# Modulation slices weighted on VectorE, the last expert's rows added from SBUF, and row pairs added by GpSimd, in a one-core transformer layer

### What is the reference?

```python
def adaln(cvec, w_mod, b_mod):
    m = jax.nn.silu(cvec) @ w_mod + b_mod          # 6 * 1024 values
    return jnp.split(m[:, None, :], 6, axis=-1)
...
    sh1, sc1, g1, sh2, sc2, g2 = adaln(cvec, w_mod, b_mod)
    h = rmsnorm(x, norm1_g) * (1 + sc1) + sh1
    q, k, v, bg, cg, xin = project(h, w_in)        # attention and a gated short convolution
...
    x = x + g1 * mixed
    h2 = rmsnorm(x, norm2_g) * (1 + sc2) + sh2
    x = x + g2 * hier_moe(h2, ...)                 # 32 experts, 2 of them for each token
    return x, k, v
...
    a = (jax.nn.silu(jnp.einsum('td,edf->tef', t, w_gate))
         * jnp.einsum('td,edf->tef', t, w_up) * gates[:, :, None])
    y = jnp.einsum('tef,efd->td', a, w_down)
...
y_sample = rmsnorm(ys, final_g)
```

### What was edited?

- The eight later slices of `w_mod` are loaded in halves. VectorE multiplies each of the eight 512-wide rows of a slice by the conditioning vector's column and adds it up (`add_rows`: 16 operations of 128x512 a slice, for the two vectors). TensorE then only adds over the partitions, with a matrix of ones, once for two slices (`pair_sum`, four places). GpSimd's fold has two additions less. The rotary tables have a tile of their own and are loaded earlier.
- The last expert (`HELD` = 31) scatters nothing. Its slots of `y_rows` are zeroed at the start of the expert stage; its 128 rows stay in SBUF as two f32r parts, and TensorE adds them into each token tile with a 0/1 matrix that VectorE makes from the token numbers. Expert 30's product with `w_down` is moved between the two halves of expert 31's first products, and its output ahead of expert 31's on VectorE.
- The tiles of the end go in the order 4, 5, 0, 1, 8, 6, 2, 3, 7, each loaded when its place in SBUF and the scatters of experts 0 to 30 are done. GpSimd adds the two rows for five tiles, VectorE for one, TensorE for three. TensorE gets three extra matmuls ahead of the sums, ScalarE an extra Sqrt.

Left out of the diff: allocation, semaphores, the bias's load into `mods`, the fold's last operations and the loops over `ORDER` of the stores and the norm.

```diff
-                    def later_slice(m):
+                    def slice_half(m, h):
                         if m == 0:
                             sp.wait_ge(s_gemv, 3)
                         else:
-                            sp.wait_ge(s_gemv2, m)
-                        sp.dma_start(wm[:], a["w_mod"][m + 4]).then_inc(s_wmb, 16)
+                            sp.wait_ge(s_acc, 16 * (m - 1) + 8 * h + 8)
+                        sp.dma_start(wm[:, 4 * h:4 * h + 4, :],
+                                     a["w_mod"][m + 4][:, 4 * h:4 * h + 4, :]
+                                     ).then_inc(s_wmh[h], 16)
...
                     for n in range(4, IN_CHUNKS):
-                        if n - 3 < NEXTRA:
-                            later_slice(n - 3)
                         chunk(n)
-                        if n == 12:
-                            sp.wait_ge(s_gemv2, NEXTRA)
+                        for m, h in HALVES_AT.get(n, []):
+                            if m:
+                                slice_half(m, h)
+                        if n == 8:
...
+                    pool.wait_ge(s_modp2, PAIRS)
+                    for b in range(2):
+                        for c in range(2):
+                            row = 32 * (2 * b + c)
+                            pool.dma_start(
+                                mod_parts[c:c + 1, :].rearrange("a (p b n) -> b a p n", b=2, n=512)[b],
+                                mods[row:row + 1, 0:2 * D].rearrange("a (p n) -> a p n", n=512)
+                            ).then_inc(s_parts, 16)
+                    pool.wait_ge(s_parts, 64)
...
+            HALVES_AT = {n: [(m, 0), (m, 1)] for m, n in enumerate([3, 4, 6, 7, 9, 10, 12])}
+            HALVES_AT |= {13: [(7, 0)], 14: [(7, 1)]}
...
-                    def keep_slice(m):
-                        dve.wait_ge(s_gemv2, m + 1)
-                        dst = mods[:, m * 512:m * 512 + 512]
+                    def keep_pair(p):
+                        dve.wait_ge(s_gemv2, p + 1)
+                        dst = mods[:, p * 512:p * 512 + 512]
                         dve.tensor_tensor(dst, PS[:, 6, :], dst, ALU.add).then_inc(s_modp2, 1)
+
+                    added = [0]
+
+                    def add_rows(m, h):
+                        dve.wait_ge(s_wmh[h], 16 * (m + 1))
+                        for k in range(4 * h, 4 * h + 4):
+                            for c in range(2):
+                                o = sums_of[m // 2 % 2][:, 2 * (m % 2) + c, :]
+                                by = c_pad[:, k, c:c + 1]
+                                if k == 0:
+                                    dve.tensor_scalar(o, wm[:, 0, :], by, None, ALU.mult
+                                                      ).then_inc(s_acc, 1)
+                                else:
+                                    dve.wait_ge(s_acc, added[0] - 1)
+                                    dve.scalar_tensor_tensor(o, wm[:, k, :], by, o, ALU.mult, ALU.add
+                                                             ).then_inc(s_acc, 1)
+                                added[0] += 1
...
-                        if n - 2 < NEXTRA:
-                            keep_slice(n - 2)
+                        if n - 2 in PAIR_AT:
+                            keep_pair(PAIR_AT.index(n - 2))
+                        for m, h in HALVES_AT.get(n, []):
+                            add_rows(m, h)
...
+                    keep_pair(2)
+                    add_rows(6, 0)
+                    add_rows(6, 1)
                     low(14)
+                    add_rows(7, 0)
...
+                    add_rows(7, 1)
...
+                    keep_pair(3)
...
-                    def slice_sum(m):
-                        pe.wait_ge(s_wmb, 16 * (m + 1))
-                        if m:
-                            pe.wait_ge(s_modp2, m)
-                        for k in range(KD):
-                            j = k % 4
-                            last = pe.matmul(PS[32 * j:32 * j + 32, 6, :], c_pad[:, k, :],
-                                             wm[:, k, :], start=k < 4, stop=k >= 4)
+                    def pair_sum(p):
+                        pe.wait_ge(s_acc, 32 * (p + 1))
+                        if p:
+                            pe.wait_ge(s_modp2, p)
+                        for j in range(4):
+                            last = pe.matmul(PS[32 * j:32 * j + 32, 6, :], ones[:, 0:32],
+                                             sums_of[p % 2][:, j, :], start=True, stop=True)
                         last.then_inc(s_gemv2, 1)
...
-                        if n - 1 < NEXTRA:
-                            slice_sum(n - 1)
+                        if n in PAIR_AT:
+                            pair_sum(PAIR_AT.index(n))
...
+                            if n == 16 and k == 1:
+                                pe.wait_ge(s_rope, 2)
+                                pair_sum(3)
+                            if n == 16 and k == 5:
+                                pe.wait_ge(s_modp2, 4)
...
+        HELD = NE - 1
+        ORDER = [4, 5, 0, 1, 8, 6, 2, 3, 7]
+        DVE_SUM = ORDER[1]
+        POOL_SUMS = ORDER[2:7]
...
+            def held_rows(t):
+
+                return xT_lo[:, 1, t, :] if t < KD else xT_hi[:, 1, 0, :]
...
+                    sp.wait_ge(s_zero, 16)
                     for b in range(2):
-                        sp.wait_ge(s_out[b], 16 * NE // 2)
-                    for t in range(NT):
+                        sp.wait_ge(s_out[b], 16 * (NE // 2 - b))
+                    for t in ORDER:
+                        if t < 6:
+                            sp.wait_ge(s_gu, 2 * (NE - [2, 1, 3][t // 2] + 1))
+                        else:
+                            sp.wait_ge(s_down, NE - [2, 1, 3][t - 6] + 1)
...
+                    pool.memset(yrows[:, 1, :], 0.0).then_inc(s_yclear, 1)
+                    pool.wait_ge(s_yclear, 1)
+                    pool.indirect_dma_start(
+                        out=y_rows, out_offset=bass.IndirectOffsetOnAxis(
+                            tab[:, HELD:HELD + 1].bitcast(U32), 0),
+                        in_=yrows[:, 1, :], in_offset=None, bounds_check=TOPK * T - 1,
+                        oob_is_err=False).then_inc(s_zero, 16)
...
-                    scatter(NE - 1)
...
+                    for t in POOL_SUMS:
+                        pool.wait_ge(s_yt[t], 16)
+                        pool.tensor_tensor(yt[:, t, 0, :], yt[:, t, 0, :], yt[:, t, 1, :],
+                                           ALU.add).then_inc(s_psum, 1)
...
+                    act.wait_ge(s_y, HELD + 1)
+                    act.activation(held_hi, yrows[:, HELD % 2, :], ACT.Copy).then_inc(s_yhi, 1)
...
+                    act.activation(fss[:, 0, 1:2], eps_col[:], ACT.Sqrt)
+                    act.wait_ge(s_out[0], 16 * NE // 2)
+                    act.wait_ge(s_ylo, 1)
+                    for i, t in enumerate(ORDER):
+                        act.wait_ge(s_x3, i + 1)
...
+                        if n == HELD:
+                            blend(n - 1)
+                            out(n - 1)
                         product(n)
                         if n + 2 < NE:
                             xlow(n + 2)
-                        if n >= 1:
+                        if 1 <= n < HELD:
                             blend(n - 1)
-                    out(NE - 2)
                     blend(NE - 1)
+                    dve.tensor_copy(held_id[:], tabg[:, HELD:HELD + 1]).then_inc(s_heldid, 1)
+                    dve.wait_ge(s_heldid, 1)
+                    for t in range(NT):
+                        dve.scalar_tensor_tensor(
+                            held_rows(t), slot_id[:], float(t * P),
+                            held_id[:].to_broadcast([P, P]), ALU.add, ALU.is_equal
+                            ).then_inc(s_heldhot, 1)
                     out(NE - 1)
+                    dve.wait_ge(s_yhi, 1)
+                    dve.tensor_tensor(held_lo, yrows[:, HELD % 2, :], raw(held_hi),
+                                      ALU.subtract).then_inc(s_ylo, 1)
...
-                    def combine(t):
-                        x, first = yt[:, t, 0, :].rearrange("p (k n) -> p k n", k=KD), None
-                        if t in DVE_SUMS:
-                            dve.wait_ge(s_yt[t], 16)
-                            dve.tensor_tensor(yt[:, t, 0, :], yt[:, t, 0, :], yt[:, t, 1, :],
-                                              ALU.add).then_inc(s_dsum, 1)
-                            dve.wait_ge(s_dsum, DVE_SUMS.index(t) + 1)
-                            first = x
-                        else:
-                            dve.wait_ge(s_sum, PE_SUMS.index(t) + 1)
-                            first = PS[:, 2 * (t % 4):2 * (t % 4) + 2, :].rearrange(
-                                "p a (k n) -> p (a k) n", n=P)
-                        dve.tensor_tensor(x, first, cat[:, :, t * P:(t + 1) * P], ALU.add
```

(190 more changed lines are left out.)

4 lines of the change are left out of this document (1 added, 3 removed).

### What does the profiler show before the change?

How to read it: one execution, slowest core, us unless ns; L and a number is a source line. 1 busy time by engine, 2 the same in 40 slices (tenths; PEclk the granted TensorE clock), 3 DMA queues, 4 the chain that set the end, 5 groups by cost and what they waited for, 6 DMA issues and landing times. The chain is left out here.

```text
span 953.7 us, 12069 instructions
## 1 busy us (share of the span) xinstructions
PE 899.6 (94%) x4643; PEld 685.2 (72%) x4643; DVE 582.6 (61%) x809; ACT 395.5 (41%) x599; POOL 170.1 (18%) x120
## 2 busy tenths in 40 slices
PE   4899999999998999979999978999999999999946
PEld 3779889999995555568888856677677676776612
DVE  5543223232236666525787866988888878888428
ACT  5541210111114666524355436545555555455014
POOL 0010000300003920011011111333233233232100
PEclk9999999999999999989999989999999999999978
DMA  9635536311200300052122179999999999997277
GB/s 371 272 119 199 195 136 229 113 35 37 70 23 23 110 2 2 1 191 89 51 83 67 71 281 384 365 377 362 375 364 357 358 373 362 363 373 302 76 307 303
DMA packets 38836, 194.81 MB, mean 204 GB/s; under 512 B 9901, under 2 KB 10957, under 8 KB 22893
## 3 DMA queue, kind: packets, MB, share of 16 engines
q1 hardware_dynamic: 29272, 174.82, 48.9%
q0 software_dynamic: 9504, 19.19, 5.4%
HBM read 182.15 MB, written 26.51 MB: 219 GB/s over the span
## 5 line engine op out<-in xcount | busy, mean ns | idle before, releaser
L2064 DVE TENSOR_TENSOR gu_lo<-w_gu,gu_hi 128x2048 fp32r<-128x2048 f32 x62 | 141.7, 2287 | 48.1 <-ACT gu_hi L1980 48.0
L901 PE MATMUL PS<-h_hi,w_hi 128*128 128x384 f32 (+1 forms) x432 | 150.1, 347 | 3.4 <-DVE h_lo L655 2.8
L903 PE MATMUL PS<-h_lo,w_hi 128*128 128x384 f32 (+1 forms) x432 | 146.8, 340 | 0.0
L905 PE MATMUL PS<-h_hi,w_lo 128*128 128x384 f32 (+1 forms) x432 | 146.2, 339 | 0.0
L1980 ACT ACTIVATE gu_hi<-w_gu 128x2048 fp32r<-128x2048 f32 x62 | 118.2, 1908 | 8.3 <-DMA w_gu<-in_w_gu 8.0
L2235 PE MATMUL PS<-gu_hi,xT_hi 128*128 128x512 f32 x256 | 115.9, 453 | 1.2 <-DVE xT_lo L2117 1.2
L2270 PE MATMUL PS<-w_d,aT 128*128 128x512 f32 x256 | 115.2, 593 | 1.2 <-DVE yrows L2092 1.2
L1929 POOL DMA_INDIRECT y_rows<-yrows,tab x32 | 69.4, 2168 | 214.8 <-DVE yrows L2092 214.8
L2237 PE MATMUL PS<-gu_hi,xT_lo 128*128 128x512 f32 x256 | 101.0, 394 | 0.0
L2236 PE MATMUL PS<-gu_lo,xT_hi 128*128 128x512 f32 x256 | 100.7, 393 | 0.0
L901 PEld LDWEIGHTS PS<-h_hi,w_hi 128*128 128x128 f32 x432 | 81.9, 189 | 13.4 <-issue 12.1
(11 more groups left out here) (234 smaller groups left out, 1408.6 us busy)
## 6 DMA issues: line engine op xcount, KB each, us to landing
w_gu<-in_w_gu SPq DMA_DIRECT2D x64, 1024.0 KB, 10.9
w_d<-in_w_down SPq DMA_DIRECT2D x32, 1024.0 KB
wm<-in_w_mod SPq DMA_DIRECT2D x10, 2048.0 KB, 8.1
w_raw<-in_w_in SPq DMA_DIRECT2D x18, 512.0 KB, 8.6
yt<-y_rows SPq DMA_DIRECT2D x9, 1024.0 KB, 14.0
xt<-in_x_all SPq DMA_DIRECT2D x9, 512.0 KB, 3.5
h_rows<-h SPq DMA_DIRECT2D x9, 512.0 KB, 2.6
y_all<-yt SPq DMA_DIRECT2D x9, 512.0 KB, 4.4
```

The source lines that it names most:

```text
L901: pe.matmul(o, w_hi[b][:, k, :], h_hi[:, k, tok], start=k == 0, stop=False)
L903: pe.matmul(o, w_hi[b][:, k, :], h_lo[:, k, tok], start=False, stop=False)
L905: last = pe.matmul(o, w_lo[b][:, k, :], h_hi[:, k, tok], start=False, stop=k == KD - 1)
L2064: dve.tensor_tensor(gu_lo[:, n % 3, h, :], w_gu[:, n % 3, h, :], raw(gu_hi[n % 2][:, h, :]), ALU.subtract).then_inc(s_lo, 1)
```

### How long did it take before?

| | |
|---|---|
| median of 3 runs | 955.39 us (954.33 to 956.11) |
| profiled execution | 955.48 us, span in the trace 953.7 us |
| PE (TensorE matmul) busy | 899.6 us, 94% of the span |
| DVE (VectorE) busy | 582.6 us, 61% |
| ACT (ScalarE) busy | 395.5 us, 41% |
| POOL (GpSimd) busy | 170.1 us, 18% |
| TensorE's granted clock, mean | 0.978 |
| DMA | 194.81 MB, mean 204 GB/s |

### Faster or slower?

Faster: a run takes 1.4% less time than it did.

The kernel took 941.23 us (median of 4 runs, 940.41 to 942.19) against 955.12 us before: ratio 0.9863, 95% interval 0.9851 to 0.9874: 13.9 us faster by the medians, about 13 us by the ratio. The profiled execution's span is 939.1 us against 953.7 us. 941.5 us was forecast.

What follows compares the result with a forecast made beforehand. It took TensorE to bound the projection, with VectorE keeping up on average. Projection 9 us plus end 5.5 us less zeroing 0.5 us made 14 us gained: 941.5 us, range 936 to 948.

Steps and rivals of the forecast that it cites:

- The slices on TensorE: Projection, bounded by TensorE: eight slices of 1.92 us, about 16 us, go; four pair sums of about 1 us come; 12 us given back.
- VectorE's operations: Projection: a 128x512 scalar_tensor_tensor takes 0.65 us, a slice's sixteen 10 us; VectorE needs near 33 us in three chunks' 38 us.
- The way to the other side: Projection: 128x512 operations take 1.0 us, VectorE outlasts the chunks by 24 us, time about 962 us; chance of slower 0.04.
- VectorE late with `w_lo`: Projection: `low` comes about 1 us late in some chunks; 3 us taken off, leaving 9 us gained.
- The data for the sums 8 us earlier: End: expert 30's rows scattered about 8 us earlier, data there near 911; sums about 28 us against 26.82; 5.5 us gained.
- The zeroing costs 0.5 us: Zeroing the slots may cost 0.5 us.

### Why was the prediction right, and which of its terms were not?

The main cause of the gain is TensorE's time in two places where it is the bound. In the projection, weighting the later modulation slices on VectorE took matmuls out of TensorE's queue; with that part alone the kernel took 946.13 us against 953.71 us, 7.6 us less. At the end, keeping the last expert's rows in SBUF let the read-back of the other rows start during the last expert, and GpSimd's additions made room on TensorE for the matmuls that this costs; with the expert stage and the end alone changed the kernel took 947.93 us, 6.0 us less. The two add up to the whole. The forecast, 941.5 us against a measured 941.23 us, had both mechanisms right, but two terms were mis-sized, one cause was wrong, and two effects of the clock weren't foreseen. In the two traces the projection fell 1.3 us short of the forecast, the end was 1.1 us above it and the attention gave 1.4 us for which the forecast had no term. That the sum came out within 0.3 us is in part luck.

**The slices on TensorE: 16 us taken away, 4 us put back, 12 us net. The net was right.** Two slices of before start 14.72 us apart (66.66 and 81.38 us, the second is the row below) and a chunk without one takes 12.67 us, so a slice cost 2.05 us and eight 16.4 us. A pair sum costs 1.2 us (0.99 us, and 0.1 us more than the usual 0.176 us between records on either side), four 4.8 us. Net 11.6 us. The kernel that never waits for `w_lo` shows the same: from the last wait ahead of the changed code to the attention it took 222.06 us (60.04 to 282.1), against 233.65 us before (60.15 to 293.8).

```profile
81.38 1.92 PE L921 MATMUL PS<-wm,c_pad 128*32 128x512 f32 x16
```

**VectorE's operations: 0.65 us each, 10 us a slice. Right.** Timeline of VectorE after the change, one gated step and two slices:

```profile
80.43 1.67 DVE L764 SCALAR_TENSOR_TENSOR cat<-PS,bias_d,work 128x128 f32<-128x128 f32 x3
82.01 0.87 DVE L748 TENSOR_SCALAR modA<-wm,c_pad 128x512 f32<-128x512 f32 x2
82.80 9.36 DVE L752 SCALAR_TENSOR_TENSOR modA<-wm,c_pad,modA 128x512 f32<-128x512 f32 x14
92.08 1.22 DVE L637 TENSOR_TENSOR w_lo<-w_raw,w_hi 128x1024 fp32r<-128x1024 f32 x1
93.22 0.88 DVE L748 TENSOR_SCALAR modA<-wm,c_pad 128x512 f32<-128x512 f32 x2
```

Fourteen operations in 9.36 us are 0.669 us each (the 745 ns of a record overlap with the next), and a slice takes 92.08 - 82.01 = 10.07 us. In a stretch of three chunks VectorE was busy for 31.1 of 40.7 us, where the forecast had 33 of 38 us. The way to the other side, operations of 1.0 us and a time of 962 us, fell with this row.

**VectorE late with `w_lo` by about 1 us in some chunks, 3 us in all. Mis-sized.** The row at 92.08 us shows the mechanism: `w_lo` for the next chunk waits behind a gated step and a whole slice, and ends when the chunk should have begun. TensorE shows it as an idle time:

```profile
93.44 0.41 PE L938 MATMUL PS<-h_hi,w_hi 128*128 128x384 f32 x1 [0.65 <-DVE w_lo L637]
...
134.12 0.41 PE L938 MATMUL PS<-h_hi,w_hi 128*128 128x384 f32 x1 [1.24 <-DVE w_lo L637]
...
174.79 0.41 PE L938 MATMUL PS<-h_hi,w_hi 128*128 128x384 f32 x1 [1.25 <-DVE w_lo L637]
```

The waits are 3.1 us, as forecast, but each cost about 0.23 us more than its length: from the pair sum at 146.95 us to the next at 187.63 us are 40.68 us with one wait of 1.25 us in them, and 39.20 us in a kernel without the wait. That kernel has the same VectorE work in another order, `w_lo` made between a slice's two halves. It took 936.74 us, ratio 0.9817 against 0.9863 for the change, 4.4 us less by the ratios; in the traces the projection is shorter by 3.85 us, where 3 us were taken off. So the projection gave 7.7 us (11.6 less 3.85) where 9 (12 less 3) were forecast.

**The data for the sums 8 us earlier, 28 us of sums, 5.5 us gained. Mis-sized in both parts; the gain was 6.6 us.** The sums started 3.7 us behind the experts' last matmul, that of the product with `w_down`, against 13.5 us before: 9.8 us earlier. They lasted 30.3 us where 26.8 us were measured before and 28 forecast: the held rows' matmuls, 36 of 0.23 us, and 48 f32 records at 0.427 us are 28.8 us by themselves, and TensorE waited 0.6 us for GpSimd, for which the forecast had no term. The forecast's own two sizes, 8 us earlier and 1.2 us longer, make 6.8 us and not the 5.5 us that were put down; nothing was named for the other 1.3 us. Both sizes were too small (9.8 and 3.5 us came), and their errors nearly cancelled.

The two halves of this change work only together. Behind the experts' last matmul lay 47.9 us before and 41.3 us after. With the last expert scattered and read back like the others, and all else kept, it was 46.8 us, and the kernel took 947.39 us: the read-back again starts late, and GpSimd's additions and the new order alone give 1.1 us. With the rows kept but GpSimd's additions left to TensorE it was 48.9 us, 1 us more than before the change, and the kernel took 948.61 us: the sums start early but last 37.7 us.

**Left out of the forecast: the clock at the end.** Before the change TensorE idled 12.86 us ahead of the sums, and its granted clock was 0.50 (1.2 of 2.4 GHz) from 912 to 924 us, so that the first six records of the sums came 0.85 us apart instead of 0.43 us. After the change it works without such a gap (three extra matmuls, then the sums) and the clock stays at 1.00. When the kernel before was given thirteen extra matmuls in that gap and nothing else, it took 952.9 us against 954.6 us, 1.9 us less by the ratio, and its sums lasted 24.3 us instead of 26.8. So some 2 us of the end's 6.6 us are probably the clock, which the early start of the sums brings along; in the changed kernel itself no run shows that share by itself. The Trainium skill, TensorE: Matmul & The Clock Gate, Part 1, has these two levels and puts the lower one down to an idle engine; the trace agrees, 0.50 behind the idle time and 1.00 with the gap filled.

**The zeroing costs 0.5 us. The size came out, the cause was wrong.** From the first to the last `w_down` record the experts took 310.2 us before and 310.8 us after. Without the held rows, where nothing is zeroed but expert 30's product is still moved ahead, they took 310.8 us too; with the expert stage of before, 310.3 us. So the 0.5 us go with the move, and the zeroing costs nothing that can be seen. The move leaves expert 31's silu, product and transposes with no matmuls to hide behind: TensorE idled 0.99 us for `act_a` and 0.47 us for `aT` there, where before it had one wait of 1.25 us.

**Not foreseen: 1.4 us in the attention, whose code is unchanged.** Four-microsecond stretches of the two traces, at the same place of the attention, first before and then after:

```profile
301.80:305.80 4.00, 3.78 (x22) 2.29 (x22) 3.09 (x10) 2.88 (x9) 3.73 (x3) 0.68 0.00 0
```

```profile
294.80:298.80 4.00, 3.77 (x30) 2.39 (x30) 3.73 (x13) 3.15 (x10) 3.72 (x3) 1.00 0.00 0
```

The clock fell to 0.68 in that stretch before and stayed at 1.00 after, though TensorE had been busy alike in the four microseconds ahead of it (2.35 and 2.36 us) and had waited alike (1.73 us at the longest, in both). From the first to the last product for the scores are 97.3 us before and 95.9 us after. It isn't the work of the change's code alone: the kernel without the held rows, the same as the full change up to that point, had the low clock there (0.57) in its profiled execution, and the kernel with the end alone changed, whose slices are those of before, had not. Of the eight traces taken, three have the low clock there and five haven't; the third is that of the kernel before with the filled gap at the end, which is the same as the kernel before up to there (0.71). What decides it stays open. It probably comes and goes within one kernel: that kernel's profiled execution, with the low stretch, took 953.17 us at a mean granted clock of 0.986, and the three of its eleven that had 0.988 took 951.0 to 951.6 us. In the two traces it made up for the projection's shortfall; how much of it is in the medians isn't shown.

The Trainium skill, GPSIMD Engine Reference, section 8, says that GpSimd shares its SBUF interfaces with VectorE and contends with instructions that have two SBUF inputs. The trace agrees: VectorE's product with `final_g`, both inputs in SBUF, took 2.08 to 2.09 us instead of 1.28 us in the four of its nine times that began during GpSimd's additions, and at most 1.29 us without GpSimd's sums, while the addition of the residual, one input in PSUM, stayed at 1.21 to 1.22 us. The Trainium skill, GPSIMD Engine Reference, section 4.1, puts a two-input operation at about twice VectorE's time on GpSimd; here it was 2.36 against 1.22 us at its fastest, and 3.2 us at the median.

### What carries over to other kernels?

Work moved from the bounding engine to one with room is worth its full time only if it doesn't stand ahead of what the bounding engine waits for next: here 3.85 us of 11.6 were lost to the order on VectorE, and came back by putting the short, urgent operation between two halves of the long one. At the end of a kernel, what the last piece writes and reads back through DRAM is worth keeping on chip, but count the work that the bounding engine gets for it, and which engine then paces the pieces: here the early start gained nothing until GpSimd took over a part of the sums. When an idle gap ahead of matmuls is closed, add what the lower clock had cost behind it.

### What did the runs show of the hardware that wasn't expected?

- GpSimd's f32 addition of 128x1024 took 2.36 us at its fastest and 3.2 us at the median while VectorE worked, and VectorE's product of two SBUF tensors took 2.09 us instead of 1.28 us beside it.
- The granted clock can fall at a place whose code is the same in kernels that don't show it: at the start of the attention three of eight traces show it, 0.68 and 0.71 with the code of before and 0.57 without the held rows, and the others 1.00, for about 1.4 us of time.
- A wait of TensorE of 1.25 us for its next operand cost about 0.23 us more than its length (40.68 against 39.20 us from one pair sum to the next).
